# A head pair's query blocks in alternating order in a forgetting attention

**Profile.** How to read it: one execution, slowest core, us unless ns; L and a number is a source line. 1 busy time by engine, 2 the same in 40 slices (tenths; PEclk the granted TensorE clock), 3 DMA queues, 4 the chain that set the end, 5 groups by cost and what they waited for, 6 DMA issues and landing times. The chain is left out here.

```text
span 3320.6 us, 60339 instructions
## 1 busy us (share of the span) xinstructions
PE 3082.7 (93%) x22136; PEld 2829.7 (85%) x22136; DVE 1255.3 (38%) x2353; ACT 976.7 (29%) x1953; POOL 1059.0 (32%) x1080
## 2 busy tenths in 40 slices
PE   7999998999998998788999999999895999998997
PEld 6999998998897898555888777777695999998997
DVE  6433333234407332555121033333536333333335
ACT  5333333001201111345100044444245333332002
POOL 0444442333220221022211155555271444442331
PEclk9999999999998999899999999999897999999998
DMA  7222214221102212210211199999442222214212
GB/s 229 79 77 77 77 65 162 71 82 41 42 26 59 58 39 68 95 46 23 62 51 41 46 320 336 326 335 333 129 128 65 78 77 77 77 59 172 98 58 79
DMA packets 289046, 362.68 MB, mean 109 GB/s; under 512 B 19232, under 2 KB 204012, under 8 KB 287604
## 3 DMA queue, kind: packets, MB, share of 16 engines
q1 hardware_dynamic: 264148, 284.99, 26.6%
q0 software_dynamic: 24736, 75.52, 6.6%
HBM read 314.24 MB, written 46.20 MB: 109 GB/s over the span
## 5 line engine op out<-in xcount | busy, mean ns | idle before, releaser
L801 PE MATMUL u_b<-xc_hi_f,u_w_hi 128*128 128x272 f32 x2464 | 717.7, 291 | 35.3 <-DVE br L900 15.0
L801 PE MATMUL u_b<-xc_hi_f,u_w_lo 128*128 128x272 f32 x2464 | 715.7, 290 | 0.0
L801 PE MATMUL u_b<-xc_lo_f,u_w_hi 128*128 128x272 f32 x2464 | 712.2, 289 | 0.0
L801 PEld LDWEIGHTS u_b<-xc_hi_f,u_w_hi 128*128 128x128 f32 x2464 | 466.5, 189 | 36.8 <-issue 36.8
L801 PEld LDWEIGHTS u_b<-xc_lo_f,u_w_hi 128*128 128x128 f32 x2464 | 467.5, 190 | 0.0
L801 PEld LDWEIGHTS u_b<-xc_hi_f,u_w_lo 128*128 128x128 f32 x2464 | 466.4, 189 | 0.0
L770 POOL TENSOR_TENSOR u_w_lo<-br,u_w_hi 128x512 fp32r<-128x512 f32 x231 | 298.5, 1316 | 335.8 <-ACT u_w_hi L822 335.8
L900 DVE TENSOR_TENSOR br<-br,u_b 128x272 f32<-128x272 f32 x440 | 184.2, 435 | 552.4 <-PE u_b L801 545.5
L834 ACT COPY br<-u_b 128x272 f32<-128x272 f32 x352 | 126.5, 386 | 424.5 <-PE u_b L801 423.3
L1082 DVE SCALAR_TENSOR_TENSOR br<-f_acc,br 128x1092 f32 x80 | 103.5, 1294 | 323.6 <-PE f_acc L214 323.6
L2968 POOL DMA_DIRECT2D br<-cache_fox_v x256 | 138.4, 541 | 176.7 <-PE d_ov L3050 141.9
(11 more groups left out here) (450 smaller groups left out, 6347.9 us busy)
## 6 DMA issues: line engine op xcount, KB each, us to landing
br<-cache_fox_k SPq DMA_DIRECT2D x256, 256.0 KB, 5.6
br<-cache_fox_v POOLq DMA_DIRECT2D x256, 256.0 KB, 5.5
hid_d<-br SPq DMA_DIRECT2D x44, 544.0 KB, 3.1
mem<-w_ffn_down SPq DMA_DIRECT2D x80, 256.0 KB, 2.9
mem<-w_out SPq DMA_DIRECT2D x24, 512.0 KB, 4.1
mem<-w_ffn_gate SPq DMA_DIRECT2D x11, 1024.0 KB, 5.6
br<-w_ffn_up SPq DMA_DIRECT2D x11, 1024.0 KB, 5.5
br<-w_ffn_gate SPq DMA_DIRECT2D x11, 1024.0 KB, 5.6
```

The source lines that it names most:

```text
L801: mm = nc.tensor.matmul(dst, wt[:, q, k, :], src[:, q, k, :], start=(k == 0 and x == 0 and q not in (3, 6)), stop=(k == H - 1 and x == 2), ...
```

**Starting point.**

| What | Before |
|---|---|
| Time, median of three runs | 3319.87 us |
| The profiled execution's own time | 3322.62 us |
| Its span | 3320.6 us |
| TensorE busy over the span | 3082.7 us (93%) |
| VectorE, ScalarE, GpSimd busy | 1255.3, 976.7, 1059.0 us |
| Granted TensorE clock, mean | 0.965 of full speed |
| The stage of the change, 1421 to 1574 us | 153.00 us, TensorE busy 130.52, VectorE 86.97, ScalarE 79.73 |
| One pair in the middle of it, 1466 to 1502 us | 36.00 us, TensorE busy 31.52, clock 1.00 |

**Computes.**

```
c_all = lax.cumsum(log_sigmoid(fl + b_forget), axis=1)
def block(args):                       # one query block of 128
    qi, ci, st = args
    s = jnp.einsum('bqhd,bkhd->bhqk', qi, k) * scale
    s = s + ci.transpose(0, 2, 1)[..., None] - ckT
    s = jnp.where(kpos[None, :] <= qpos[:, None], s, -jnp.inf)
    p = jax.nn.softmax(s, axis=-1)
    return jnp.einsum('bhqk,bkhd->bqhd', p, v)
```

**Patch.** A pair's blocks come in the order 7, 0, 6, 1, 5, 2, 4, 3. The work of each block and its program stay as they are. The count of earlier units that have keys before the diagonal, which a wait needs, is now summed up, since block 0 is no longer the last of its pair.

```
     def block_of(n):
-        return NCH - 1 - n % NCH
+        half, short = divmod(n % NCH, 2)
+        return half if short else NCH - 1 - half
+
+    def longer(n):
+        return sum(1 for m in range(n) if block_of(m) > 0)
...
-                    done = 2 * (n - n // NCH)
+                    done = 2 * longer(n)
```

**Outcome.** The kernel needs nearly the same time, 0.44% more.

The changed kernel took 3339.11 us, the median of five runs (3334.45 to 3339.45); beside it the kernel before took 3321.80 us (3319.83 to 3326.34). The ratio is 1.0044, with a 95% interval of 1.0029 to 1.0058: slower by 0.3 to 0.6%, and by 17.3 us between the medians.

The account below looks back on a forecast made before the run. TensorE was taken to bound the stage, busy 31.5 of a pair's 36 us. New idle of 30 us less 8 and 5 us given back made 17 us net, all on the path: 3337 us, range 3327 to 3350.

Parts of the forecast that it names:

- The step from the old pair start to every long block: In the new order each long block idles TensorE as block 7 did at a pair's start; 30 us in all.
- the work that stands between: Between a long block's scores and turn: short block's turn, half the earlier long block's products, short block's scores; 2.0 to 2.7 us.
- The give-back: Old waits of TensorE that would go: 8 us at pair starts and for exponentials, perhaps 5 of 6.8 us for VectorE's copies.
- The strongest way to the other side: Short units run deep enough beside long ones that only freed copy and exponential waits count, 6.8 + 3.0 us; about 3310 us.
- The rival that the falling order is needed: Follow-up rival: the rest of the stage is fitted to falling order; any other costs, rising 10 us or more above the kernel before.

**Why the prediction was right.**

**The main cause.** TensorE, whose work fills the stage, waits for a long block's chain of VectorE and ScalarE, since the alternating order leaves only short work to cover it. From the end of block 7's scores to its turn the chain takes 5.15 us, and the work between fills little over 2 us of that; the waits are 2.97, 2.28, 1.58 and 0.89 us for the blocks with 8, 7, 6 and 5 blocks of keys (blocks 7, 6, 5 and 4). The stage became 17.5 us longer; TensorE's waits in it rose from 21.5 to 35.6 us. With VectorE's passes and the exponentials of the long blocks cut short, the alternating and the falling order took 3308.2 and 3308.9 us, and the stage 135.7 and 135.9 us, where the uncut kernels had 168.1 and 150.6. As far as these runs resolve, about 5 us either way, the order costs only by way of that chain.

**The step from the old pair start to every long block was right.** The prediction read one spot of the trace before, where block 7 follows a short block and TensorE idles 1.70 and 0.42 us, took its 5.14 us from scores to turn as the length of the chain, shortened it by the measured passes for the narrower blocks, and set against it what would stand between. Its chains, 5.14, 4.6, 4.1 and 3.7 us, were measured as 5.15, 4.66, 4.18 and 3.70. It gave waits of 3.1, 2.5, 1.7 and 1.0 us, 30 us in all; measured were 28 us (2.97 us at three pair starts, and 2.28 + 1.58 + 0.89 in each of four pairs). The 2 us too many lie in the work that stands between, put at 2.0 to 2.7 us and measured as 2.2 to 2.8.

**The give-back was too small.** The prediction took 8 us off for waits of the falling order that would go, those at the old pair starts and those of turns for exponentials, and 5 us of the 6.8 us in which the second turn of a long block waited for VectorE to copy out the first. All 6.8 us went, 15 us in all: after the change no second turn waits for a copy. VectorE is done with the short block by the time a long block is turned, as its copies show, before and then after: ahead of them it idled 0.8 us for TensorE's turns, and now idles 12.1 us.

```profile
L2553 DVE COPY mem<-p_ptp 128x512 f32<-128x512 f32 x24 | 16.1, 672 | 0.8 <-PE p_ptp L2450 0.8
```

```profile
L2557 DVE COPY mem<-p_ptp 128x512 f32<-128x512 f32 x24 | 16.4, 685 | 12.1 <-PE p_ptp L2454 12.1
```

**A term was left out, and it hid the two misses.** Waits alone made the stage 14.1 us longer. The other 3.4 us are TensorE's own busy time, for the same 1184 matmuls. The prediction had nothing for it. It goes with the lower of TensorE's two clock levels, 1.2 in place of 2.4 GHz, for some microseconds after the longest pauses: at the third pair's start, after waits of 1.27 and 1.71 us, the granted clock over 6 us was 0.72, and 16 products took 1.98 us where they take 1.09 at full clock. With the waits filled by spare transposes the stage came back from 168.1 to 163.2 us. The sum of 30 - 8 - 5 = 17 us thus met the 17.3 us measured by errors that cancelled: 28 - 15 = 13 us is what its own terms measured; 1 us of further waits, most of it at the start of the first pair, which it had left out, and 3.4 us of busy time make up the stage's 17.5 us. The mechanism was right; that the number came within 0.3 us was luck.

The Trainium skill says of this, in TensorE: Matmul & The Clock Gate, the section on the HAM clock gate, that the engine has these two levels and that activity lifts the lower one; the trace agrees, with 1.98 and 1.09 us for the same products. The Trainium skill holds on the same page, in its section on the PE-mode transpose, that the full clock doesn't engage for transposes. The run with spare transposes speaks against it as far as one profile can: transposes were all that was added, and the stretches that had fallen stayed at a granted clock of 1.00. Here the measurement decides, with a reserve: one of the three pair starts had kept its full clock without them, so chance isn't excluded.

**The strongest way to the other side did not come.** It was that the waits would be covered and only the freed copy and exponential waits count, for about 3310 us. The copy waits did go, but the long chains were in the open.

**The rival that the falling order is needed fell too.** With a pair's blocks in rising order, from 128 to 1024 keys, the time was 0.9998 (0.9988 to 1.0007) of the kernel before. Within a pair both orders put blocks of like size side by side, and in both the chain is covered for the most part: behind the first wait of the stage TensorE waits for it 8.1 us in falling order and 1.7 us in rising order. The rising order traded the pair starts' waits for second turns that wait 12.6 us for VectorE's copies, where they waited 6.8, so it gained nothing.

What stays open is how the chain's cost divides between VectorE's passes and ScalarE's exponentials, since both were cut at once, and why TensorE's clock fell at the third and fourth pair starts and not at the second.

**What to carry to other kernels.**

Where one engine's work must cover another's latency, put units of like size side by side: a long unit's chain is covered by what stands between its two ends in the program, and alternating long with short left each long chain in the open here. Before reordering, look for the one spot in the old trace where the new neighbourhood already occurs, measure its chain and its wait there, and scale it. Count what the reorder frees on the helper engines as well (here 6.8 us of copy waits), and allow for the clock after longer pauses.

**What the runs showed of the hardware.**

In the one profile of the changed kernel, waits of 1.3 and 1.7 us close together were followed at two of three pair starts by matmuls at the lower clock level: from 1511 to 1517 us and from 1551 to 1557 us the granted clock was 0.72. So it was behind block 6's waits of 1.00 and 1.28 us in the first pair, from 1442 to 1448 us. The second pair's start had the same waits as the third and fourth, and from 1472.5 to 1478.5 us the clock was 1.00 there. With spare transposes in the waits the granted clock was 1.00 in the second to the fourth pair, in one profile, and they cost nothing: a pair took 38.8 us with them, from 1465.65 to 1504.45 us, as the changed kernel's undisturbed pair did from 1467.36 to 1506.17 us.
